# One layer of a hybrid mLSTM / Fourier / conv-SwiGLU block on 8 cores: gate units, w_ada blocks, scan products, loads and pieces put in other places

## The edit

- The last pair of each head (latent, its final state isn't returned) no longer forms its state products and update; for the first pair of each prompt, where the state is zero, the two products with the state and the scaled copy of it are left out.
- In the last pair of the last head the gate unit 158 stands behind the pair's output products instead of ahead of them, and ScalarE does the sigmoid of unit 159 after the variance steps; the first eight end steps come ahead of the transpositions of the gate rows and of the prompts' n.
- The 64 blocks of w_ada go with 150 gate units in place of 128.
- In the last head ScalarE copies all transposed tiles out of PSUM (before: VectorE the even, ScalarE the odd), into two banks by turns for the first of them, and ScalarE does the scaling of HS ahead of the sigmoid.
- The first mixT tile is loaded in two parts, 15 blocks and the last one; the loads of x, position rows and g1 in the merge are issued by ScalarE's queue in place of SyncE's; the prompts' row of g1 comes in four pieces, each as soon as its quarter of the buffer is free.

```diff
+LASTP = len(PAIRS) - 1
+
+
+def zero_state(n):
+
+    return PAIRS[n][0] >= 1 and PAIRS[n][1] == 0
+
+
...
-        if (gi + 1) * 64 // 128 > gi * 64 // 128 and na < 64:
+        if (gi + 1) * 64 // 150 > gi * 64 // 150 and na < 64:
...
-                    hold.wait_ge(*V.of(("cst", h - 1, 19, d)))
+                    hold.wait_ge(*V.of(("cst", h - 1, 18, d)))
+                    hold.wait_ge(*S.of(("cb", h - 1, 19, d)))
...
             side(NH, k)
+            if k == 6:
+                hold.wait_ge(*V.of("nrow"))
+                sp.dma_start(out=o_n.rearrange("s d h (j p) -> (s d h j) p", p=128), in_=nrow[:]).then_inc(*L_on.up(0, 16))
+                hold.wait_ge(*V.of("gmrow"))
+                for q in range(4):
+                    sp.dma_start(out=g_scr[q // 2, q % 2].rearrange("(k n) -> k n", n=128), in_=gmrow[:, q, :]).then_inc(
+                        *L_gs.up(0, 16))
 
...
     def hg_place(h, i):
 
-        return 4 if h == NH - 1 else 4 + i % 2
+        return 4 + i % 2 if h < NH - 1 or i < ES_FIRST - 1 else 4
+
+    def hg_line(h, i):
+
+        return S if h == NH - 1 else (V, S)[i % 2]
...
                 vp = Vp[n % 2]
                 for d, i, sq in chains(n):
-                    claim(d)
                     hold.wait_ge(*S.of(("vp", h, n, d)))
                     if n == 0:
                         hold.wait_ge(*V.of(("dense", h, ("kt", 4))))
                         hold.wait_ge(*S.of(("dense", h, ("kt", 4))))
+                    if n == LASTP:
+                        continue
+                    claim(d)
                     for jj in range(2):
                         mm = pe.matmul(PS[d][:, jj * 256:(jj + 1) * 256], lhsT=kh[:, i, jj * 128:(jj + 1) * 128],
                                        rhs=vp[d][:, 0:256], start=True, stop=True)
                     mm.then_inc(*P.up(("st", h, n, d)))
                     taken[d] = (V, ("cst", h, n, d))
-                claim(4)
-                for d, i, sq in chains(n):
-                    for jj in range(2):
-                        mm = pe.matmul(PS[4][:, d * 2 + jj:d * 2 + jj + 1], lhsT=kh[:, i, jj * 128:(jj + 1) * 128],
-                                       rhs=vp[d][:, 256:257], start=True, stop=True)
-                mm.then_inc(*P.up(("stn", h, n)))
-                taken[4] = (V, ("cst", h, n, 1))
-                fill(FILL[h * 40 + 2 * n])
+                if n < LASTP:
+                    claim(4)
+                    for d, i, sq in chains(n):
+                        for jj in range(2):
+                            mm = pe.matmul(PS[4][:, d * 2 + jj:d * 2 + jj + 1], lhsT=kh[:, i, jj * 128:(jj + 1) * 128],
+                                           rhs=vp[d][:, 256:257], start=True, stop=True)
+                    mm.then_inc(*P.up(("stn", h, n)))
+                    taken[4] = (V, ("cst", h, n, 1))
+                if (h, n) != (NH - 1, LASTN):
+                    fill(FILL[h * 40 + 2 * n])
                 for d, i, sq in chains(n):
                     claim(2 + d)
                     hold.wait_ge(*V.of(("pt", h, 4)))
-                    pe.matmul(PS[2 + d][:, 0:257], lhsT=PT[:, d, i, :], rhs=vp[d][:], start=True, stop=False)
-                    hold.wait_ge(*S.of(("cb", h, n, d)))
-                    for jj in range(2):
+                    mm = pe.matmul(PS[2 + d][:, 0:257], lhsT=PT[:, d, i, :], rhs=vp[d][:], start=True,
+                                   stop=zero_state(n))
+                    if not zero_state(n):
+                        hold.wait_ge(*S.of(("cb", h, n, d)))
+                    for jj in range(0 if zero_state(n) else 2):
                         mm = pe.matmul(PS[2 + d][:, 0:257], lhsT=qT[:, jj, i * 128:(i + 1) * 128],
                                        rhs=Cbf[sq][d][:, jj, :], start=False, stop=(jj == 1))
                     mm.then_inc(*P.up(("num", h, n, d)))
                     taken[2 + d] = (S if first_visit(n, d, i) else V, ("hs", h, n, d))
+                if (h, n) == (NH - 1, LASTN):
+                    fill(FILL[158])
                 fill(FILL[h * 40 + 2 * n + 1])
+        side = 0
+        for _ in range(ES_FIRST):
+            end_step(NH - 1, side)
+            side += 1
...
+                if h < NH - 1:
+                    hold.wait_ge(*P.of(("o", h, i)))
+                    act.activation(out=so[b2][:], in_=PS[6 + b2][:, 0:256], func=AF.Sigmoid).then_inc(*S.up(("so", h, i)))
                 hold.wait_ge(*V.of(("hrs", h)))
                 act.activation(out=hn[b2][:], in_=HS[:, i, :], func=AF.Identity, bias=hrs[:, i, 1:2],
                                scale=hrs[:, i, 0:1]).then_inc(*S.up(("hn", h, i)))
-            if i > 0 and (i - 1) % 2 == 1:
+                if h == NH - 1:
+                    hold.wait_ge(*P.of(("o", h, i)))
+                    act.activation(out=so[b2][:], in_=PS[6 + b2][:, 0:256], func=AF.Sigmoid).then_inc(*S.up(("so", h, i)))
+            if i > 0 and hg_line(h, i - 1) is S:
...
-                elif sq == 0:
+                else:
                     hold.wait_ge(*CS[d].of(h))
                     hold.wait_ge(*S.of("WI"))
-                else:
-                    hold.wait_ge(*G.of(("c0", h, PAIRS[n][0], d)))
-                    if n - 1 >= 0 and PAIRS[n][0] == 2:
-                        hold.wait_ge(*P.of(("num", h, PAIRS.index((1, 1)), d)))
-                    elif h > 0:
-                        hold.wait_ge(*P.of(("num", h - 1, PAIRS.index((2, 1)), d)))
                 act.mul(out=Cbf[sq][d][:], in_=Cst[sq][d][:], mul=WI[:, d * 4 + h, i:i + 1]).then_inc(*S.up(("cb", h, n, d)))
...
-                if PAIRS[n][0] >= 1 and PAIRS[n][1] == 0:
-                    scale_c(h, n)
                 fill(FILL[h * 40 + 2 * n])
                 if n + 1 < len(PAIRS):
                     scale_v(h, n + 1)
                 if pair_after(n) is not None:
                     scale_c(h, pair_after(n))
-                fill(FILL[h * 40 + 2 * n + 1])
+                if (h, n) != (NH - 1, LASTN):
+                    fill(FILL[h * 40 + 2 * n + 1])
...
+            if h == NH - 1:
+                fill(FILL[159])
...
+                    if n == LASTP:
+                        continue
                     col = d * 4 + h
                     hold.wait_ge(*P.of(("st", h, n, d)))
-                    hold.wait_ge(*S.of(("cb", h, n, d)))
+                    if zero_state(n):
+                        hold.wait_ge(*G.of(("c0", h, PAIRS[n][0], d)))
+                    else:
+                        hold.wait_ge(*S.of(("cb", h, n, d)))
...
+        for i in range(ES_FIRST):
+            end_step(NH - 1, i)
+            if i % 2 == 1:
+                fold_piece(dve, V, hold, i // 2)
...
-            if cbk == 4:
-                load_x(sp, hold, 0)
-                sp.dma_start(out=slots[1][:], in_=posemb[0:128, :]).then_inc(*L_pt6.up(0, 16))
-            if cbk == 9:
-                hold.wait_ge(*G.of(("x6pos", 0)))
-                load_x(sp, hold, 1)
-                sp.dma_start(out=g1bc[:], in_=posemb[128:256, :]).then_inc(*L_pt6.up(1, 16))
-            if cbk == 14:
-                hold.wait_ge(*G.of(("x6pos", 1)))
-                sp.dma_start(out=g1bc[:], in_=g_scr[0, 0].partition_broadcast(128)).then_inc(*L_g1.up(0, 16))
...
+            if cbk == 4:
+                load_x(act, hold, 0)
+                act.dma_start(out=slots[1][:], in_=posemb[0:128, :]).then_inc(*L_pt6.up(0, 16))
+            if cbk == 9:
+                hold.wait_ge(*G.of(("x6pos", 0)))
+                load_x(act, hold, 1)
+                act.dma_start(out=g1bc[:], in_=posemb[128:256, :]).then_inc(*L_pt6.up(1, 16))
+            if cbk == 14:
+                hold.wait_ge(*G.of(("x6pos", 1)))
+                act.dma_start(out=g1bc[:], in_=g_scr[0, 0].partition_broadcast(128)).then_inc(*L_g1.up(0, 16))
...
+        if i == 0:
+            for m in (65, 70):
+                hold.wait_ge(*MXO[m % NMX].of(m))
+            eng.dma_start(out=mxt[0][:, 0:15, :], in_=mixT_d[0:15, :, 0:128].rearrange("k p t -> p k t")).then_inc(
+                *MXF[0].up(None, 16))
+            mix_landed(hold, 0)
+            eng.dma_start(out=mxt[0][:, 15, :], in_=mixT_d[15, :, 0:128]).then_inc(*MXF[0].up(0, 16))
+            return
...
-                hold.wait_ge(*V.of(("rr", 15)))
-                sp.dma_start(out=g1bc[:], in_=g_scr[0, 1].partition_broadcast(128)).then_inc(*L_g1.up(1, 16))
+                for c4 in range(4):
+                    hold.wait_ge(*V.of(("g1y", 15, c4)))
+                    sp.dma_start(out=g1bc[:, c4 * 512:(c4 + 1) * 512],
+                                 in_=g_scr[0, 1, c4 * 512:(c4 + 1) * 512].partition_broadcast(128)).then_inc(
+                                     *L_g1p[c4].up(0, 16))
...
-            hold.wait_ge(*L_g1.of(cnd(i)))
 
             def gate(cb4):
+                hold.wait_ge(*(L_g1 if i < 16 else L_g1p[cb4]).of(0))
...
```

More of the change, by code:

```diff
@@ L61 @@
         VISIT.setdefault(_i, []).append((_n, _d))
+LASTP = len(PAIRS) - 1
+def zero_state(n):
```

(22 more changed lines are left out.)

## What the kernel has to compute

```python
def _layer(x, cond, C0, n0, m0, ...):
    mod = jax.nn.silu(cond) @ w_ada + b_ada
    sh1, sc1, g1, sh2, sc2, g2 = split(mod, 6)
    h = _layernorm(x) * (1.0 + sc1) + sh1
    q, k, v, o, gates, fr, ga, gb = split(h @ w_in)
    hm, C, n, m = _mlstm_bidir(q * HEAD_DIM ** -0.5, k, v, gates + b_gate, C0, n0, m0)   # chunks of state C, n, m
    hm = sigmoid(o) * (_layernorm(hm) * w_hnorm)
    fr = fft2(fr, norm="ortho").real                                                     # per channel group
    mixed = sigmoid(ga) * (hm @ w_br_m) + sigmoid(gb) * (fr @ w_br_f)
    x = _layernorm(ALPHA * x + g1 * (mixed @ w_out), ln1_g, ln1_b)
    h = _layernorm(x) * (1.0 + sc2) + sh2
    y = (silu(gate) * val) @ w_down          # val, gate: width-3 depthwise convolution of h @ w_up
    x = _layernorm(ALPHA * x + g2 * y, ln2_g, ln2_b)
    return x, C, n, m
# prompts: C0 = n0 = m0 = 0, the final C, n, m are outputs
# latent tokens: C0, n0, m0 are inputs, position embedding added to x, the final state is not returned
```

## Where the time went without the edit

| what | value |
|---|---|
| device time of the slowest core, 3 runs | 4489.91, 4475.96, 4852.13 us; median 4489.91 us |
| profiled execution: its own time | 4477.69 us |
| its span, slowest core (all: 4453.0 to 4476.2) | 4476.2 us |
| granted TensorE clock, mean of each core | 0.990 to 0.992 |
| busy PE / DVE / ACT / POOL | 95% / 48% / 28% / 12% |
| chain that ended last: PE / DMA / DVE / issue | 88% / 7% / 2% / 1% |
| largest lines of that chain | w_up (L2324) 34%, w_down (L2514) 17%, gate units (L935) 11% |

### Profiler output for the unedited kernel

The page is one execution under the profiler, slowest core; times in us unless marked ns, Lnnn a source line. Parts: engine busy times, 40 slices in busy tenths (PEclk is TensorE's granted clock), DMA queues, the critical chain, the costliest instruction groups (busy, mean ns, idle before and its releaser), DMA issues.

```text
span 4476.2 us, 65214 instructions; the slowest of 8 cores (4453.0 to 4476.2 us)
## 1 busy us (share of the span) xinstructions
PE 4256.8 (95%) x24131; PEld 2161.6 (48%) x24131; DVE 2170.1 (48%) x4369; ACT 1256.1 (28%) x2123; POOL 545.6 (12%) x500
## 2 busy tenths in 40 slices
PE   2599999999999899899999999999999999999999
PEld 1365575565575554444444444444444444444444
DVE  3633323324234555688755555555555552112444
ACT  2534224234234221167632322232223220000000
POOL 3200000000000235565200000000000000000000
PEclk9999999999999999999999999999999999999999
DMA  9736425336332169877442332332323427337553
GB/s 198 181 58 116 83 54 116 77 59 120 68 62 71 39 173 226 222 199 203 117 80 56 65 78 64 66 62 62 78 56 65 96 64 263 133 134 256 200 185 117
DMA packets 261576, 517.14 MB, mean 116 GB/s; under 512 B 61072, under 2 KB 186544, under 8 KB 238480
## 3 DMA queue, kind: packets, MB, share of 16 engines
q0 software_dynamic: 47568, 216.09, 25.1%
q1 hardware_dynamic: 163872, 259.13, 18.3%
q10 hardware_dynamic: 49824, 37.76, 3.2%
HBM read 565.88 MB, written 145.28 MB: 159 GB/s over the span
## 4 chain that ended last, share of the span: by engine, by line
PE 88%; DMA 7%; DVE 2%; issue 1%; ACT 1%; POOL 0%; SPq 0%; DVEq 0%; ACTq 0%; POOLq 0%
PE ps L2324 34%; PE ps L2514 17%; PE ps L935 11%; PE ps L976 6%; PE ps L2075 5%; PE ps L1004 3%; PE ps L914 3%; DMA wbuf<-w_ada 2%; DMA wad<-w_ada 2%; PE ps L1897 2%; PE ps L1070 2%; DMA sgb_over<-sg_d 1%; PE ps L1017 1%; PE ps L1884 1%; PE ps L1035 1%
## 5 line engine op out<-in xcount | busy, mean ns | idle before, releaser
L2324 PE MATMUL ps<-h2T_over,wu 128*128 128x512 bf16 x7040 | 1521.1, 379 | 0.0
L2324 PEld LDWEIGHTS ps<-h2T_over,wu 128*128 128x128 bf16 x7040 | 688.7, 98 | 829.6 <-issue 1.7
L2514 PE MATMUL ps<-wd,zb 128*128 128x512 bf16 x3432 | 740.9, 379 | 0.0
L2345 ACT ACTIVATE cbuf<-ps,cvT 128x512 f32<-128x512 f32 x440 | 341.4, 777 | 972.8 <-PE ps L2324 972.8
L935 PE MATMUL ps<-hT,wbuf 128*128 128x512 bf16 x2560 | 584.4, 382 | 0.0
L2514 PEld LDWEIGHTS ps<-wd,zb 128*128 128x128 bf16 x3432 | 335.8, 98 | 404.9
L2382 DVE SCALAR_TENSOR_TENSOR cbuf<-ps,cvT,cbuf 128x511 f32<-128x511 f32 x352 | 263.6, 749 | 447.8 <-ACT cbuf L2345 447.8
L935 PEld LDWEIGHTS ps<-hT,wbuf 128*128 128x128 bf16 x2560 | 245.4, 98 | 271.6 <-issue 8.1
L2075 PE MATMUL ps<-wout,mxt_over 128*128 128x512 bf16 x1280 | 288.5, 385 | 9.5 <-DMA mxt_over<-mixT_d 7.7
L976 PE MATMUL ps<-hT,wbuf 128*128 128x512 bf16 x1280 | 289.9, 385 | 4.2 <-DVE hT L395 4.2
L2385 DVE SCALAR_TENSOR_TENSOR cbuf<-ps,cvT,cbuf 128x511 f32<-128x511 f32 x352 | 264.1, 750 | 38.1 <-DVE cbuf L2382 1.9
(11 more groups left out here) (299 smaller groups left out, 4091.8 us busy)
## 6 DMA issues: line engine op xcount, KB each, us to landing
zb<-z_d SPq DMA_DIRECT2D x80, 704.0 KB, 6.9
wu<-w_up POOLq DMA_DIRECT2D x44, 1024.0 KB, 8.5
wad<-w_ada POOLq DMA_DIRECT2D x64, 512.0 KB, 6.3
wbuf<-w_in POOLq DMA_DIRECT2D x31, 1024.0 KB, 12.5
z_d<-zs SPq DMA_DIRECT2D x44, 640.0 KB, 4.0
wdb_d<-w_down POOLq DMA_DIRECT2D x44, 512.0 KB, 12.4
sg_d<-sgs SPq DMA_DIRECT2D x160, 128.0 KB, 2.1
x_d<-slot_over POOLq DMA_DIRECT2D x20, 1024.0 KB, 8.6
```

What stands on the lines that cost most here:

```text
L2324: mm = pe.matmul(PS[b][:, :], lhsT=wus[n % NWU][:, k, (j % 2) * 128:(j % 2 + 1) * 128], rhs=h2T[tb][:, k, :], start=(k == 0), stop=(k == K ...
L2345: act.activation(out=cb[:, part, tb * 512:(tb + 1) * 512], in_=PS[up_bank(s)][:, :], func=AF.Identity, bias=cvT[:, 3, blk:blk + 1], scale= ...
L2514: mm = pe.matmul(PS[bk][:, :], lhsT=zb[u % 2][jp][:, jl, ti * 128:(ti + 1) * 128], rhs=wd[jp][:, jl, qq * 512:(qq + 1) * 512], start=(jg = ...
```

## Timing with the edit

About level: a run takes 0.37% less time than it did.

The changed kernel takes 0.9963 of the time before (95% interval 0.9952 to 0.9975): faster by 0.37%, about 16 us. The executions behind this ratio lie between 4462.2 and 4469.9 us, those of the kernel before beside them between 4476.0 and 4489.9; the profiled one has a span of 4467.0 us (cores 4444.6 to 4467.0) beside 4476.2 us before.

What follows compares the result with a forecast made beforehand. TensorE, busy for 95% of the span, was taken as the bound; 9 + 5 + 6 + 2 + 1 = 23 us, kept as 20, took 4476 to 4456 us, reported as 4461, 8 times in 10 between 4440 and 4482 us.

Steps and rivals of the forecast that it cites:

- the price of the products: Last pair's state products 3.4 us, prompts' first-pair state matmuls 5.8 us; together 9 us off TensorE, straight off the time.
- the w_ada waits: TensorE's 10.1 us of waits for w_ada blocks: 2.34 gate units between blocks instead of 2 saves half, 5 us.
- the first mixT tile: Loaded in two parts, it saves 2 of TensorE's 7.7 us of waits there.
- two undisturbed times: Times of the kernel before, 14 us apart; for this the reported time was put at 4461 us, above 4456.
- the 3 us taken off: Sum of 23 us kept as 20, as some waits will only move.
- Behind the last scan: Waits of 4.4 us for row copies and 4.3 for first hg, mostly covered by the new order: 6 us.
- The prompts' row in pieces: Loading the prompts' row in pieces saves 1 of 1.7 us of TensorE's wait.
- The x loads on ScalarE's queue: Loads of x moved to ScalarE's queue: nothing counted.
- The prediction's case for no gain at all: Merge: ScalarE stops three times, some 10 us each, for GpSimd's position sums; TensorE waits, ending about 4490 us or slightly above.

## Review

### Why the prediction was right in direction and wrong in size

**The outcome and its main cause.** The prediction was 4461 us, 0.6% under the median before, from a sum of 23 us cut to 20, and it put nearly all its chance on a change of under 2%. The kernel got faster by 0.37% (interval 0.25% to 0.48%), some 16 us; the executions compared have a mean of 4482.1 us before and of 4465.8 after. The main cause of the gain is the new order behind the last head's scan: alone it gave a ratio of 0.9984, 7 us, all of it in the two stretches behind the scan (140.3 us before, 133.8 with this part alone, 133.1 with the whole change). Second come the products left out, alone 0.9988, 5.4 us. The steps that failed are the price of the products (9 us in the sum, about 5.5 measured) and that of the w_ada waits (5 us in the sum, 1.4 measured); the first mixT tile (2 us in the sum) gave nothing either, and a cost or scatter of about 2 us in the merge was not in it. Of the 29 us between 4461 and the median before, moreover, only 20 come from the sum. The other 9 come from comparing a time reckoned from the profiled 4476 us with the higher of two undisturbed times. That 4461 us lies only 5 us from the 4465.8 measured says little for the terms: they add up to 23 us where the measured ones add up to 13, and the 3 us taken off were a round deduction.

**The products: taken for 9 us, worth 4 to 5.5.** The prediction divided the busy time of a group by its number: 57.6 us / 320 = 0.18 us for a 128x257 product, 48.8 / 320 = 0.15 for a 128x256 one. The sentence beside the page before, that busy time divided by number is what one of them takes of the engine, doesn't hold here: these groups stand one to four products at a time between others, and each group's busy time has in it the overlap with the next. The starts in the timeline say 0.11 us for one 128x257 product and 0.54 us for all eight state products of a pair: 32 x 0.11 + 4 x 0.54 = 5.7 us. With these products left out and nothing else changed the kernel got 5.4 us faster (interval 0.4 to 11 us), and on the four cores of its trace that can be read the heads lost some 4 us besides waits. In the whole change the stretch of the heads fell by 6.9 us, of which 1.4 are waits. The page before had the right price too: the v products of the same size, which run in long rows, have 142.5 us for 1280, 0.11 us each. With the waits for w_ada this is the term that missed by most.

**The waits for w_ada: taken for 5 us, worth about 1.4.** The prediction reckoned with 2.34 gate units between two blocks in place of 2 and took half the wait. But a block goes with a whole unit: with 64 blocks over 150 units 21 of the 63 gaps become three units and 42 stay at two. The wait fell from 7.3 to 4.4 us (mean over the cores) with this part alone, and to 5.5 to 6.1 us in the four executions that have the rest of the change too. Why less is left there stays open.

**Behind the last scan: taken for 6 us, worth 7.2.** The size came out near, the mechanism was half right, and that the two agree is partly luck. The prediction saw a wait of 4.4 us for the row copies and one of 4.3 us for the first hg, and let the new order cover most of both. The wait for the row copies went, and so did 5.2 us of waits for VectorE's copies of the transposed tiles, which the prediction didn't count: ScalarE makes all of them now. The wait for hg wasn't covered; in all it grew from 6.6 to 12.0 us. TensorE's waits in the two stretches fell from 17.5 to 12.4 us, 5.1 of the 7.2.

What sets the time of the first hg is GpSimd, in both kernels. Its three fold operations of 4.0 to 4.2 us start 2.7 us behind the last gate-unit product, and VectorE's operations with both inputs in SBUF end 0.3 us behind them. Before, three such operations stood ahead of or at the first hg (3.69, 3.57 and 4.09 us), and it was written 15.4 us behind the last gate-unit product. With the new order, in which ScalarE does the variance steps ahead of the last sigmoid, VectorE's last variance step is through before GpSimd starts (0.18 us in place of 3.69); the first hg then stands behind two operations of GpSimd (VectorE's take 3.96 and 4.01 us) and is written 11.2 us behind that product. TensorE, which had waited 4.4 and then 4.3 to 5.1 us on the way, now waits 6.9 us at one place. Which piece of the new order does this was not tested. With GpSimd held back until VectorE had written the eighth hg (tile 7), VectorE's first operations of the end steps took 0.42 us. The Trainium skill has this on the page "SBUF — State Buffer", section "SBUF: two separate sides": VectorE and GpSimd share one port pair, it is an exclusive lock, and a VectorE operation with two SBUF inputs blocks against a GpSimd operation that reads SBUF. The trace agrees: both inputs are in SBUF, and 0.42 us become 4.

The wait of 6.9 us is what the order could have given beyond, at most; but with GpSimd held back the ratio was 0.9985 instead of 0.9963. TensorE then waited 8.0 us behind ScalarE's copy, which waited 9.0 us for a store out of one of the two transposed-tile buffers, and 5.7 us for the late weights. SyncE had issued that store late, behind a wait of 9.2 us for another store, and it took 8.5 us to land. Which of the two buffers, the late issue and the slow landing matters most was not tested.

Some of the gain is clock. On cores 0, 2, 3 and 6 of the kernel before TensorE's granted clock fell once more between 1580 and 1595 us, behind end steps with several waits, to 0.66 to 0.82 in the lowest window of 5 us (part of it at 1.2 in place of 2.4 GHz), and the stretch of the Fourier-branch products took some 1.7 us longer there than on the other four. After the change all eight cores have a granted clock of 1.00 there. That is some 0.9 us of the 4.2 in the mean.

**The first mixT tile in two parts: taken for 2 us, no gain.** The step from the merge's last product to w_out's first took 4.5 us before and 4.4 and 5.0 after. With the loads of x, positions and g1 issued by SyncE again it took 2.7 us in both executions. Kernels with the tile in one part and the loads on SyncE's queue took 4.5, 3.5 and 4.6 us, so the two parts are worth 1 to 2 us, and the queue change took them back. The likely cause is the 1 MB broadcast of g1, which ScalarE issued 15 us ahead of the tile's last piece and SyncE 26 us ahead; the broadcast wasn't moved by itself, so this isn't shown.

**The prompts' row in pieces: taken for 1 us, worth 1.4.** TensorE's wait on VectorE's rows at that place was 1.4 us in the mean over the cores and is gone. This part wasn't run by itself.

**The x loads on ScalarE's queue: counted as nothing.** In the merge TensorE's long waits stand where these loads go out, before and after. With the change VectorE still waited 9.3 and 8.7 us for the gate tiles there (9.5 and 7.9 us before; slowest core of each), on whichever queue the big loads were. The Trainium skill says on "DMA: Bandwidth & Descriptors", section "Queues, rings and completion order", that SyncE's and ScalarE's queues are rings on the same 16 DMA engines; the trace agrees in so far as the other queue didn't take the wait away. The merge was 2.3 us longer than before in the mean of two executions, but the same stage of kernels with the loads on SyncE went from 234.3 to 238.7 us, so a cost of the queue can't be read from the lengths. TensorE's waits in the merge were 14.7 to 16.2 us in five traces with SyncE's queue and 16.6 to 17.7 us in three with ScalarE's, which hints at a cost of 1 to 2 us; it isn't shown. The prediction's case for no gain at all, three stops of some 10 us of ScalarE at waits for GpSimd, didn't occur: ScalarE has no wait for GpSimd in the merge.

The sum with what was measured: 5.5 for the products, 1.4 for waits in the heads, 7.2 behind the scan, 1.4 for the prompts' row, less some 2.3 in the merge and 0.3 after it, is 13 us, beside 15 in the traces and 14 to 17 by the two ratios.

### To carry to other kernels

Price a removed matmul by the distance of starts in the timeline, or by the same shape where it runs in a long row; busy time over count overstates products that alternate with others. Before you let a new order cover a wait, look at what sets its end: here GpSimd's three folds hold VectorE for some 12 us from a fixed point behind the last gate unit, so that what counted was how many of them stand ahead of the first hg (three before, two after), and not where TensorE stands. Before a wait is taken away, look for the next one close behind it, at buffers and their stores above all: the two buffers of the transposed tiles showed no wait only while the steps ahead were slow.

### What was unexpected in the hardware

- A 128x256 float32 operation of VectorE with both inputs in SBUF took 3.96 to 4.27 us beside GpSimd's 128x2048 bfloat16 operations of 4.05 to 4.23 us, and 0.42 us without them; a 128x20 one took 3.69 us in place of 0.18, and one with 128x2048 elements 4.99 us in place of 1.2.
- It holds the other way too: with its start put off, GpSimd's first operation took 4.77 us in place of 4.07, as VectorE's fold of 1.22 us had begun 0.36 us ahead of it.
- VectorE's operations that read PSUM weren't held: in the kernel before its 32x128 copy out of PSUM took 0.27 us inside a GpSimd operation of 4.04 us, as long as in the changed kernel without one.
